# The last eight modulation units of the first expert stage wait for the gathered token rows

## Chip, cores, metric

One core of one Trainium2 chip runs the whole program. The metric is the device time of one execution in microseconds. The kernel before took 1124.46 us, the median of three runs (1124.06 to 1126.14).

## What is computed

One step of a two-layer trunk over 384 tokens of width 1024 (128 context tokens, 256 latent tokens). Layer 0 mixes with a convolution and differential attention, layer 1 with a Fourier transform. Each layer is followed by a mixture of 16 gated experts, two for each token. Every norm is modulated by shift, scale and gate rows, which are products of a conditioning vector and `w_mod`:

```python
def ada_params(cond, w_mod_l, b_mod_l):
    m = jax.nn.silu(cond) @ w_mod_l + b_mod_l
    return jnp.split(m, 6, axis=-1)

for l in range(DEPTH):
    hp = modulate(rms_norm(y_p, norm1_g[l]), sh1p, sc1p)
    ...
    op = fourier_mix(hp, w_fnet[j])          # layer 1
    y_p = y_p + g1p[:, None, :] * op
    y_p = y_p + g2p[:, None, :] * hier_moe(modulate(rms_norm(y_p, norm2_g[l]), sh2p, sc2p), *moe_args)
    ...                                      # y_s alike, with its own modulation
```

## The kernel before

The 384 tokens are three tiles (t = 0, 1, 2) of 128 rows. All engines run hand-written programs in a fixed order and meet at semaphores.

**Weights.** SyncE loads every weight unit (1 MB) into a ring of six buffers, `raw` (`load`, L300). Before a load it waits until the unit that is six places earlier in the ring is used up (`freed`, L293). For a modulation unit that is `s_plain`, counted up by TensorE when the unit has been multiplied; for all others it is `s_lo`, counted by VectorE when the unit has been split into a high and a low part. SyncE's order around the change: the last expert units, modulation units 40 to 45 (L362), a conditional part for over-full experts that isn't taken here, units 46 and 47 (L365), four `w_fnet` units (L368), then the expert units of layer 1. By the ring, unit 46 goes where unit 40 was and unit 47 where unit 41 was; the four `w_fnet` units follow on units 42 to 45, and the first two expert units of layer 1 on units 46 and 47.

**Modulation units.** There are 48 for the whole kernel. `plain(q, bank)` (L613) waits for unit q's load and multiplies it, eight matmuls that the profile shows as 16 records, into PSUM bank 7 (units 40 to 43) or 3 (44 to 47). Four units make one row set. On ScalarE, `rows(ci, bank)` (L1046) waits for the four, copies the sums out (L1051) and issues two DMAs to `modx` in DRAM (L1054). Rows 7 (units 40 to 43) and 8 (44 to 47) serve the norm in front of the second expert stage, through `finish(3)` on GpSimd.

**The end of an expert stage.** TensorE ends the last expert, ScalarE copies its result to `yrow`, and GpSimd scatters it to `ysl` in DRAM (L552). When all scatters have landed, GpSimd issues six gathers, two for each token tile (L573), each 0.5 MB; each tile has its semaphore `s_ga[t]`, which stands at 32 when both have landed. Behind the gathers GpSimd issues `load_par(2)`, two broadcasts of 1 MB for the next norm (L581), then, once the first tile has been added, the table `dftt` (L586), and once all tiles have been added the gate rows (L588). VectorE takes the tiles in turn, four operations each (L1696 to L1700).

**The start of layer 1.** ScalarE's order (L1193 to L1198) is: the router loads, `rows(7, 7)`, `rows(8, 3)`, then `squares(0)`, one square with a sum for each tile as soon as VectorE has added it (L1016), then the high parts of `w_fnet` units 0 to 2. GpSimd makes the root (L413, L414), VectorE the norm, two operations for each tile (L1457, L1459), then the low parts of `w_fnet`. TensorE's first matmuls of layer 1, `stage1` (L798), wait for the norm of all three tiles.

**TensorE's place for units 40 to 47** is L974, right behind the last expert of layer 0.

Of the kernel before, what the change touches and what calls it, by code (L numbers as in the profile page):

```python
# [19 lines left out]
TB = 3  # L20
# [99 lines left out]
def build(nc, x_prompt, x_sample, cache_k, cache_v, c, c_ctx, w_mod, b_mod, norm1_g, norm2_g, w_in_even,  # L120
# [8 lines left out]
    with ctx:  # L129
        def sem(name):  # L130
            return ctx.enter_context(nc.semaphore(name))
# [134 lines left out]
        s_ga, s_gu = [sem(f"pair_gathered{t}") for t in range(TB)], sem("pair_used")  # L266
# [329 lines left out]
        def _(pe):  # L596
# [16 lines left out]
            def plain(q, bank):  # L613


                r, kp = plain_ring(q), q % 4
                pe.wait_ge(s_raw[r % RAW], 16 * (r // RAW + 1))
                if q == 16:
                    pe.wait_ge(s_mrow, 3)
                if kp == 0 and q >= 20:  # L620
                    pe.wait_ge(s_pev, q // 4 - 4)
                w = raw[:, r % RAW, :].rearrange("p (k n) -> p k n", k=2)
                for k in range(2):
                    for j in range(4):
                        last = mm(ps[32 * j:32 * j + 32, bank, 0:256], cS[:, 2 * kp + k, :], w[:, k, 256 * j:256 * j + 256],
                                  kp + k == 0, kp + k == 4)
                last.then_inc(s_plain, 1)
# [49 lines left out]
            for l in range(2):  # L677
# [264 lines left out]
                with pe.If(cnt > 128):  # L942
                    for b in (1, 2):
                        with pe.Fori(0, NE) as e:
# [7 lines left out]
                            for u in range(6):  # L952
# [18 lines left out]
                                            last = mm(ps[:, 5 + o, :], hTo[:, kk, :], w[:, k, 512 * o:512 * o + 512], kk == 0, kk == 3)  # L971
                                last.then_inc(O["u"], 1)
                if l == 0:
                    for q in range(40, 48):  # L974
                        plain(q, (7, 3)[q // 44])

# [762 lines left out]
```

## Time and profile before

| | |
|---|---|
| median of the runs | 1124.46 us |
| profiled execution, its own time | 1122.3 us |
| its span on the core | 1120.5 us |
| mean granted clock of TensorE | 0.921 |
| TensorE busy with matmuls | 937.2 us (84%) |
| VectorE busy | 789.9 us (70%) |
| ScalarE busy | 605.3 us (54%) |
| GpSimd busy | 262.0 us (23%) |
| mean DMA rate | 280 GB/s |

All positions below are microseconds from the start of the span. The first expert stage ends on TensorE near 609 us, and layer 1's first matmul is at 654. A granted clock of 1.00 is 2.4 GHz and one of 0.50 is 1.2 GHz. In a line of the timeline the first number is the start, the second the length, and the brackets tell how long the engine had been idle and what ended the wait. A row of a stage gives its bounds, its length, the busy time (and instructions) of TensorE, its weight loads, VectorE, ScalarE and GpSimd, then the granted clock, the mean busy share of the DMA engines and GB/s. A row of a queue gives packets, MB and the share of 16 engines' time. A DMA-issuing instruction shows the time of its issue alone; the landing comes later.

### The profile page before, as it was taken

The page shows a single profiled execution, that of the slowest core. Times are in us where ns is not written, and L with a number is a line of the kernel's source. Part 1 is how long each engine was busy: PE and PEld are TensorE (multiplying, and loading weights), DVE is VectorE, ACT ScalarE, POOL GpSimd, SP SyncE. Part 2 cuts the span into 40 slices and gives each one's busy share as a digit, 9 for nine tenths or more (in the row PEclk, how much of TensorE's full clock was granted, in tenths as well). Part 3 has the DMA queues.
Part 4 walks back from the last instruction along what each step waited for, and adds up shares of the span by engine and source line. Part 5 has one row for each costly group of instructions (what it writes and reads, how often), then busy time and mean ns, then how long its engine had stood idle before and what let it go on. Part 6 is the DMA issues. An engine that isn't in the chain of part 4 may idle for free.

```text
span 1120.5 us, 14206 instructions
## 1 busy us (share of the span) xinstructions
PE 937.2 (84%) x5282; PEld 773.1 (69%) x5282; DVE 789.9 (70%) x775; ACT 605.3 (54%) x667; POOL 262.0 (23%) x235
## 2 busy tenths in 40 slices
PE   4799887595789999999999169956999999999950
PEld 2699844394578888888886035945888888888840
DVE  0688786635647989989894452455488989999826
ACT  1544355404047788787874132231478887887821
POOL 3258432301201121221221240012012121212123
PEclk9899989797799999999999579967999999999985
DMA  9956289951548999999998971232589999999814
GB/s 364 305 201 233 87 317 388 384 230 40 194 171 292 378 382 379 385 380 368 364 380 301 378 289 46 76 115 113 173 322 376 373 359 393 379 370 381 336 48 157
DMA packets 81950, 314.01 MB, mean 280 GB/s; under 512 B 16008, under 2 KB 34800, under 8 KB 57200
## 3 DMA queue, kind: packets, MB, share of 16 engines
q1 hardware_dynamic: 59840, 272.12, 65.5%
q0 software_dynamic: 16896, 39.13, 9.6%
q10 hardware_dynamic: 5168, 2.14, 0.7%
q8 instruction: 30, 0.49, 0.2%
q14 instruction: 16, 0.13, 0.0%
HBM read 307.42 MB, written 25.32 MB: 297 GB/s over the span
## 4 chain that ended last, share of the span: by engine, by line
PE 78%; DVE 8%; DMA 6%; ACT 4%; issue 2%; ACTq 1%; POOL 1%; SPq 0%; POOLq 0%; DVEq 0%
PE ps L598 74%; PE ps L859 2%; DMA raw<-in_w_mod 2%; PE ps L876 1%; DMA raw<-in_w_in_even 1%; DMA gb<-ysl,di 1%; DVE h L1457 1%; DVE h L1459 1%; DMA ysl<-yrow,gtab 1%; DVE hTl L1421 1%; DVE y L1700 1%; ACT h L1016 1%; ACTq L1054 1%; DVE gb L1697 0%; DVE gb L1699 0%
## 5 line engine op out<-in xcount | busy, mean ns | idle before, releaser
L1413 DVE TENSOR_TENSOR L<-raw,H 128x2048 fp32r<-128x2048 f32 x144 | 329.8, 2292 | 61.9 <-ACT H L1070 58.8
L598 PE MATMUL ps<-H,hTh 128*128 128x512 f32 (+1 forms) x912 | 327.3, 359 | 11.7 <-DVE hTl L1640 4.2
L1070 ACT ACTIVATE H<-raw 128x2048 fp32r<-128x2048 f32 x144 | 276.1, 1918 | 106.9 <-PE ps L598 106.9
L598 PE MATMUL ps<-L,hTh 128*128 128x512 f32 (+1 forms) x912 | 322.9, 354 | 0.0
L598 PE MATMUL ps<-H,hTl 128*128 128x512 f32 (+1 forms) x912 | 322.7, 354 | 0.0
L598 PEld LDWEIGHTS ps<-H,hTh 128*128 128x128 f32 x912 | 175.3, 192 | 35.2 <-DVE hTl L1640 4.5
L598 PEld LDWEIGHTS ps<-L,hTh 128*128 128x128 f32 x912 | 174.8, 192 | 23.1
L598 PEld LDWEIGHTS ps<-H,hTl 128*128 128x128 f32 x912 | 175.0, 192 | 21.3
L552 POOL DMA_INDIRECT ysl<-yrow,gtab x32 | 43.4, 1355 | 438.9 <-ACT yrow L1252 397.4
L1413 DVE TENSOR_TENSOR Lx<-raw,Hx 128x2048 fp32r<-128x2048 f32 x48 | 109.8, 2288 | 8.8 <-ACT Hx L1070 8.8
L1070 ACT ACTIVATE Hx<-raw 128x2048 fp32r<-128x2048 f32 x48 | 92.2, 1920 | 35.2 <-PE ps L598 35.2
L598 PE MATMUL ps<-Hx,hTh 128*128 128x512 f32 x192 | 76.1, 396 | 0.0
L1523 DVE SCALAR_TENSOR_TENSOR conv<-zpad,cw,conv 128x399 f32<-128x399 f32 x90 | 75.8, 894 | 0.4
L598 PE MATMUL ps<-raw,cS 128*32 128x256 f32 x768 | 53.8, 422 | 25.9 <-DMA raw<-in_w_mod 25.8
L545 POOL DMA_INDIRECT xg<-xs,gtab x28 | 64.5, 2302 | 46.8 <-PE ps L598 31.1
L598 PE MATMUL ps<-Lx,hTh 128*128 128x512 f32 x192 | 75.1, 391 | 0.0
L598 PE MATMUL ps<-Hx,hTl 128*128 128x512 f32 x192 | 74.9, 390 | 0.0
L1640 DVE TENSOR_TENSOR hTl<-ps,hTh 128x512 fp32r<-128x512 f32 x64 | 41.1, 683 | 30.0 <-ACT hTh L1233 30.0
L1233 ACT ACTIVATE hTh<-ps 128x512 fp32r<-128x512 f32 x64 | 34.5, 597 | 46.7 <-PE ps L598 46.7
L1009 ACT ACTIVATE H<-raw 128x2048 fp32r<-128x2048 f32 x18 | 34.0, 1908 | 47.1 <-PE ps L598 26.3
L598 PEld LDWEIGHTS ps<-raw,cS 128*32 128x32 f32 x768 | 23.5, 118 | 49.2 <-DMA raw<-in_w_mod 20.8
L482 POOL TENSOR_TENSOR conv<-conv,prod 128x399 f32<-128x399 f32 x30 | 40.9, 1363 | 62.4 <-ACT prod L1112 59.9
(238 smaller groups left out, 1163.5 us busy)
## 6 DMA issues: line engine op xcount, KB each, us to landing
raw<-in_w_gate_exp SPq DMA_DIRECT2D x64, 1024.0 KB, 7.0
raw<-in_w_up_exp SPq DMA_DIRECT2D x64, 1024.0 KB, 7.1
raw<-in_w_down_exp SPq DMA_DIRECT2D x64, 1024.0 KB, 8.0
raw<-in_w_mod SPq DMA_DIRECT2D x48, 1024.0 KB, 9.4
raw<-in_w_in_even SPq DMA_DIRECT2D x10, 1024.0 KB, 14.6
par<-modd POOLq DMA_DIRECT2D x10, 1024.0 KB, 11.3
raw<-in_w_out_even SPq DMA_DIRECT2D x4, 1024.0 KB, 12.5
raw<-in_w_fnet SPq DMA_DIRECT2D x4, 1024.0 KB, 18.2
```

Of the source, the lines that this page charges most:

```text
L482: nc.gpsimd.tensor_tensor(conv[:, 0, :], conv[:, 0, :], prod[:, tap % 2, :], ALU.add).then_inc(s_ptap, 1)
L545: pool.indirect_dma_start(out=(xg, xg1)[e % 2][:], out_offset=None, in_=xs, in_offset=bass.IndirectOffsetOnAxis(ap=gtab[:, e:e + 1], axis= ...
L552: pool.indirect_dma_start(out=ysl, out_offset=bass.IndirectOffsetOnAxis(ap=gtab[:, e:e + 1], axis=0), in_=yrow[:], in_offset=None, bounds_ ...
L598: return nc.tensor.matmul(out, a, b, start=start, stop=stop)
L859: last = nc.tensor.transpose(ps[:, k // 4, 128 * (k % 4):128 * (k % 4) + 128], v[:, k, :], ident)
L876: last = nc.tensor.transpose(ps[:, 4, 128 * k:128 * k + 128], v[:, k, :], ident)
L1009: nc.scalar.activation(H[:, g % SPL, :], raw[:, ring(g) % RAW, :], ACT.Copy).then_inc(s_hi, 1)
L1070: nc.scalar.activation(hi_lo(n, 1)[0][:, 0, :], raw[:, r % RAW, :], ACT.Copy).then_inc(s_hi, 1)
L1233: nc.scalar.activation(hTh[:, 4 * b:4 * b + 4, 128 * (e % 2):128 * (e % 2) + 128], ps[:, b, :].rearrange("p (k n) -> p k n", k=4), ACT.Cop ...
L1413: nc.vector.tensor_tensor(b[:, 0, :], raw[:, ring(base + n) % RAW, :], a[:, 0, :].bitcast(f32), ALU.subtract).then_inc(s_lo, 1)
L1523: ins = nc.vector.scalar_tensor_tensor(out=conv[:, cc, :], in0=src, scalar=cw[:, cc, tap:tap + 1], in1=conv[:, cc, :], op0=ALU.mult, op1=A ...
L1640: nc.vector.tensor_tensor(hTl[:, 4 * b:4 * b + 4, xc], ps[:, b, :].rearrange("p (k n) -> p k n", k=4), hTh[:, 4 * b:4 * b + 4, xc].bitcast ...
```

## The change

Before unit 40, TensorE waits in layer 0 until both gathers of each of the three token tiles have landed. Nothing else is changed.

```diff
@@ -971,6 +971,8 @@
                                             last = mm(ps[:, 5 + o, :], hTo[:, kk, :], w[:, k, 512 * o:512 * o + 512], kk == 0, kk == 3)
                                 last.then_inc(O["u"], 1)
                 if l == 0:
+                    for t in range(TB):
+                        pe.wait_ge(s_ga[t], 32)
                     for q in range(40, 48):
                         plain(q, (7, 3)[q // 44])
```

## Rows read from the trace of the kernel before

**Rows 1.** The chain of waits: start us, us, what; two stretches of layers 0 and 1.

```profile
611.29 7.84 DMA ysl<-yrow,gtab
...
630.45 0.76 DVE ga L1696
...
645.04 0.20 ACT h L1016
...
646.62 1.30 DVE h L1457
...
654.13 7.29 PE ps L598 x12
...
735.18 3.23 ACT h L1016 x6
```

**Rows 2.** The timeline of TensorE: the first six modulation units, and the last.

```profile
609.33 5.39 PE L598 MATMUL ps<-raw,cS 128*32 128x256 f32 x96
...
619.71 1.94 PE L598 MATMUL ps<-raw,cS 128*32 128x256 f32 x16 [1.71 <-DMA raw<-in_w_mod]
```

**Rows 3.** SyncE's issue for unit 46, and the landings of all `w_mod` loads.

```profile
610.46 0.38 SPq L306 DMA_DIRECT2D raw<-in_w_mod  x1
...
DMA to landing us min/median/max: 4.9/9.4/19.7
```

**Rows 4.** The timeline of ScalarE: rows 7 and 8, and the first square.

```profile
613.47 4.15 ACTq L1054 DMA_DIRECT2D modx<-mrow  x2
...
622.12 0.48 ACTq L1054 DMA_DIRECT2D modx<-mrow  x1
...
622.96 0.51 ACTq L1054 DMA_DIRECT2D modx<-mrow  x1
...
635.07 1.06 ACT L1016 ACTIVATE h<-y 128x1024 f32<-128x1024 f32 x1 [12.98 <-DVE y L1700]
```

**Rows 5.** The end of layer 1: chain, last gather, landings of `ysl` transfers, GpSimd's broadcast.

```profile
1082.66 3.15 DMA ysl<-yrow,gtab
...
1088.73 5.08 DMA gb<-ysl,di
...
1093.92 0.99 POOL L573 DMA_INDIRECT gb<-ysl,di  x1 [0.30 <-issue]
1094.90 0.62 POOL L583 DMA_DIRECT2D par<-in_final_norm_g  x1
...
DMA to landing us min/median/max: 3.1/5.1/6.4
...
par<-in_final_norm_g POOLq DMA_DIRECT2D x1, 512.0 KB, 6.5
```

**Rows 6.** Queues: SyncE's, GpSimd's in 619:634, ScalarE's in 611:619; stage 611:613.

```profile
q1 hardware_dynamic: 2828, 2.86, 60.3%
q0 software_dynamic: 685, 2.54, 43.5%
...
q10 hardware_dynamic: 1237, 0.03, 9.0%
...
611.00:613.00 2.00, 2.00 (x44) 1.17 (x36) 0.00 (x0) 0.00 (x0) 0.96 (x1) 1.00 0.75 160
```

**Rows 7.** The last expert's matmuls in the chain of layer 1, and a stage behind.

```profile
1075.09 5.70 PE ps L598 x24
...
1083.00:1084.00 1.00, 0.00 (x0) 0.00 (x0) 0.00 (x0) 0.00 (x0) 0.63 (x1) 0.50 0.00 0
```

**Rows 8.** The timeline of GpSimd in layer 0, behind the gathers.

```profile
628.49 1.55 POOL L430 DMA_DIRECT2D par<-modd  x2
635.34 0.56 POOL L586 DMA_DIRECT2D dftt<-in_dft  x1 [5.30 <-DVE y L1700]
```

**Rows 9.** The timeline of VectorE: all tiles added, and the splits of `w_fnet`.

```profile
644.12 0.06 DVE L1702 MEMSET rt<- 128x1 f32 x1
...
653.99 6.95 DVE L1403 TENSOR_TENSOR L<-raw,H 128x2048 fp32r<-128x2048 f32 x3
```

## What I expect the change to do

> **What bounds the kernel now.** I read the chain of waits first, in the stretch where the first expert stage ends and layer 1 begins. TensorE leaves the chain with the last expert's matmuls and comes back at 654.13. Between the two lie the last scatter to `ysl` (7.84 us from its issue), the gathers of the token rows (the first work of VectorE is 19.16 us behind the scatter's issue), three rounds of four VectorE operations, one square on ScalarE, the root on GpSimd and the six operations of the norm [rows 1]. So the stretch is bound by a small transfer, then by VectorE. TensorE has nothing to do there but the eight modulation units. Today it starts them at once: six in 5.39 us, and the last at 619.71, when its weights have come [rows 2]. They are far off the chain.
>
> The second view is that of the queues. Units 46 and 47 are not in SBUF when unit 40 starts: the ring has six buffers, and the first of their loads is issued at 610.46 [rows 3] and the other 0.9 us later, each just after unit 40 or 41 has been multiplied. ScalarE then copies the two sums out (rows 7 and 8) and sends them to DRAM, and only behind these does it take the squares of layer 1 [rows 4]. Today that costs nothing, since row 8 is out at 623.47 (622.96 + 0.51) and the first square waits for VectorE until 635.07. Here is what the change reaches: whatever delays unit 47 delays every square, and with it the root and the norm.
>
> **What the change removes.** No operation is removed. The loads of units 46 and 47, of the four `w_fnet` units and of two expert units move from beside the scatter and the gathers to behind them. What those transfers cost without the loads is shown by the end of layer 1, where the same code runs and no weights are left: the scatter takes 3.15 us in place of 7.84, the last of the six gathers is issued 11.26 us after the scatter (1093.92 - 1082.66), and no landing is over 6.4 us [rows 5]. The first VectorE operation starts 1088.73 + 5.08 + 0.11 = 1093.92 there, 11.26 us after the scatter, against 19.16 (630.45 - 611.29) here. That is a **gain of 7.9 us** at VectorE's first operation. The router's small loads are beside the scatter here and not in layer 1; their queue took 9.0% of 8 us [rows 6], 0.7 us, so I take 7.2. The four operations for each of three tiles (13.67 us, 630.45 to 644.12) would then end near 637 [rows 1, 9].
>
> **What the change adds.** I follow the eight units.
> 1. All three tiles are gathered at 611.29 + 11.26 + 6.4 + 0.7 = 629.7. With the median landing of 5.1 and no router loads it is 627.7, the lower bound.
> 2. Unit 40 starts then. TensorE has been idle since 609.3, and its clock is at the low level (1.2 GHz): in layer 1 it ended at 1080.79 (1075.09 + 5.70) and the granted clock was 0.50 from 1083 on [rows 7]. A unit of 16 matmul records took 1.94 us at that level, against 5.39 / 6 = 0.90 at the high one [rows 2]. Unit 40 is done at 631.6, unit 41 at 633.6.
> 3. SyncE issues the load of unit 46 at 631.8 and of unit 47 at 633.8 (0.2 us behind, as 610.46 is behind 609.33 + 0.90). In front of SyncE's wait for unit 40 nothing else is held; behind it are unit 47, `w_fnet` and the expert loads.
> 4. These two loads now meet GpSimd's transfers. `load_par(2)`, 2 x 1024 KB, is issued right behind the gathers, today at 628.49; `dftt`, 1152 KB, when the first tile is added, today at 635.34 [rows 8]; the gate, 1024 KB, when all are, which today is 644.12 [rows 9]. They follow VectorE and GpSimd, so all come some 7 us earlier (621.3, 628.1, 637). In layer 1 the gathers and 0.5 MB behind them were in 18.7 us after the scatter (1094.90 + 6.5) [rows 5], which is 630.7 here. At 0.39 MB/us until 632.8 another 0.8 MB go, so 3.3 - 0.5 - 0.8 = 2.0 MB are left, and 1.0 MB of the gate comes on top: SyncE's queue has company all the way. From 619 to 634, when both queues had work, SyncE's moved 2.86 MB and GpSimd's 2.54 MB in 15 us [rows 6], so SyncE gets 0.19 MB/us. First bytes come about 1 us after the issue (610.46; the DMA share of 611 to 613 is 0.75) [rows 6]. Units 46 and 47 are 2.1 MB: 632.8 + 11.0 = **643.8**. The bounds: the shortest landing of any `w_mod` load is 4.9 us, the longest 19.7 [rows 3], and without company the pair would need 2.1 / 0.38 = 5.5 us, to 638.3.
> 5. Unit 47 takes 1.94 us (TensorE idle since unit 46, some 5 us): 645.7. Row 8 costs ScalarE 1.8 us from the end of the unit (621.65) to the end of its second DMA issue (623.47) [rows 2, 4]: 647.6. Today's other pair of issues took 4.15 us, where this one took 1.35 (622.12 to 623.47) [rows 4], so up to 2.8 us more are possible.
> 6. Three squares back to back, 3.23 us [rows 1]: 650.8. Today only the last square remains by then. The root, from the end of the last square (645.24) to the norm (646.62), 1.38 us [rows 1]: 652.2.
>
> The norm starts at 652.2 in place of 646.62: **5.6 us later**. The 7.2 us gained at the gathers are lost, because ScalarE stands at row 8 while VectorE is done at 637.
>
> **What comes after.** VectorE's three splits of `w_fnet` take 6.95 us beside stage 1's 7.29 [rows 1, 9], in the same order, and shift with the norm. They need units 0 to 2 of `w_fnet`, which now queue behind 47: 2.1 + 3.15 MB on SyncE's queue and 3.0 on GpSimd's at 0.37 give 655, and ScalarE, at 1.91 us for each of its three (its row in the page's costliest groups), is ready for the last by 654.6; so the last high part comes at 657 and VectorE asks for it after 652.2 + 7.5 + 4.6 = 664. Covered, by 7 us. Had the cover gone, the delay would be ScalarE's split, 1.8 us each. Stage 1 starts at half clock before and after: the pause in front of it is 32 us now and 14 us then, and the clock had fallen 3 us after the last matmul [rows 7]. Were it warm, TensorE would save some 3 us of its 7.29, but VectorE's 6.95 would keep all but 0.3 of it. `finish(3)`, which needs row 8 in DRAM, feeds the second expert stage and has tens of us.
>
> A rule of the Trainium skill speaks against this change: "DMA: Bandwidth & Descriptors", in "Queues, rings and completion order", says that each DMA engine takes turns among the queues that have work, a packet at a time. The 2.86 and 2.54 MB of SyncE's and GpSimd's queues agree. By the rule unit 47 lands at about 643.8; if SyncE's queue came first it would be 638.3. None of the terms above needs the page.
>
> **Rivals.**
> - *A, the forecast, 70%:* unit 47's load, which can't start before the gathers have ended, sets the squares. +5.6 us; its own range is +2.3 (landing at 640.5) to +10.5 (landing 2 us later, and a row 8 that stalls 2.8).
> - *B, the loads have the engines nearly to themselves, 23%:* GpSimd's transfers are further on than I think and unit 47 lands near 638.3. It then meets a TensorE that is still fast (0.90), and the norm starts at 638.3 + 0.9 + 1.8 + 3.2 + 1.4 = 645.6, 1.0 us earlier than today: within 0.2%. For it speaks that the unit-46 load landed in under 7 us today; against it that GpSimd had little in flight then.
> - *C, faster, 4%:* the gathers' gain survives in part. Place: the wait of ScalarE at row 8. The norm starts 7.3 us after the landing of unit 47 when TensorE is fast, so C decides below a landing of 637.1 (2.2 us less than today's). That takes the lower bound of the gathers, 627.7, and the shortest landing: 627.7 + 3.9 + 0.2 + 4.9 = 636.7, norm at 644.0, -2.6 us. The full 7.2 us can't come, since the units can't start before all rows are in.
> - *D, much slower, 3%:* unit 47's load is also held by `w_fnet`, issued 2 us behind it, as today's 19.7 us landing shows is possible; +10.5 to +15 (633.8 + 19.7 + 8.4 = 661.9).
>
> **How the numbers follow.** The profiled execution took 1122.3 us (span 1120.5), so it would be 1127.9. The median of the runs is 1124.46, which gives 1130.1. The range takes in B and A but for their ends: 1123.3 to 1135.0. About 0.2% (2.2 us) is what a measurement here can tell from no change. Faster by more 4%, within 23%, slower 73%.
>
> **What would show it.** In the trace after: the scatter at 3.2 to 4 us and VectorE's first operation some 7 us earlier; unit 40 near 630 at about 1.9 us; TensorE waiting for the `w_mod` loads before units 46 and 47; VectorE's last addition near 637 and then a pause of VectorE of 15 us; the chain running over the `w_mod` load, row 8 and six records of squares. I am wrong if unit 47 lands before 640, if the gathers don't speed up (then it is slower still, by up to 7 us), or if the squares don't stand behind row 8.

## The result and the profile after

The changed kernel took 1131.05 us (median of 10 runs, 1128.9 to 1136.12) against 1124.54 before (10 runs): ratio 1.0063, 95% interval 1.0049 to 1.0078, so 5.5 to 8.8 us slower. The profiled execution took 1130.43 us, its span 1128.6.

The chain of waits of the changed kernel, in the stretch of [rows 1]:

```profile
613.20 2.92 DMA ysl<-yrow,gtab
...
621.90 6.41 DMA yrow<-ysl,di
628.30 2.72 issue
631.02 3.67 PE ps L598 x32
634.72 10.62 DMA raw<-in_w_mod
645.34 0.04 issue
645.38 1.98 PE ps L598 x16
647.38 0.39 ACT mrow L1053
...
648.63 5.15 DMA modx<-mrow
...
653.81 1.30 DVE h L1459
...
661.32 6.51 PE ps L598 x12
```

Before, this chain went from the gathers to VectorE's additions. Now it goes from the gathers to units 40 and 41 (the 2.72 us of "issue" fit the wait for the last gather, issued at 624.49), to the load of a modulation unit, to unit 47, to row 8 (`mrow`) and then to the norm. VectorE's additions are no longer in it. The timelines of TensorE, ScalarE, VectorE and GpSimd in the changed kernel show the same from the engines' side:

```profile
631.02 7.09 PE L598 MATMUL ps<-raw,cS 128*32 128x256 f32 x96 [19.72 <-issue]
641.67 1.94 PE L598 MATMUL ps<-raw,cS 128*32 128x256 f32 x16 [3.56 <-DMA raw<-in_w_mod]
645.38 1.94 PE L598 MATMUL ps<-raw,cS 128*32 128x256 f32 x16 [1.78 <-DMA raw<-in_w_mod]
...
647.38 0.38 ACT L1053 ACTIVATE mrow<-ps 128x256 f32<-128x256 f32 x1 [10.55 <-PE ps L598]
647.80 1.34 ACTq L1056 DMA_DIRECT2D modx<-mrow  x2
649.19 1.06 ACT L1018 ACTIVATE h<-y 128x1024 f32<-128x1024 f32 x1 [1.42 <-issue]
...
624.64 0.75 DVE L1698 TENSOR_SCALAR ga<-ga,rt 128x1024 f32<-128x1024 f32 x1 [21.19 <-DMA gb<-ysl,di]
...
638.30 0.06 DVE L1704 MEMSET rt<- 128x1 f32 x1
653.81 1.29 DVE L1459 SCALAR_TENSOR_TENSOR h<-y,small,par 128x1024 f32<-128x1024 f32 x1 [15.45 <-POOL small L414]
...
652.59 0.19 POOL L413 TENSOR_SCALAR small<-small 128x3 f32<-128x3 f32 x1 [13.24 <-ACT h L1018]
```

One link of the chain must not be taken at its word. It puts the norm down to row 8's transfer to DRAM (`modx`), which landed at 653.78, just ahead of it. The norm does not wait for that transfer: VectorE's timeline names GpSimd's root, GpSimd's names ScalarE's squares, and with the squares moved ahead of row 8 (below) the norm starts before unit 47 is even multiplied. The path from row 8 to the norm is the three squares (649.19) and the root (652.59).

VectorE has added all rows at 638.30 and then stands for 15.45 us. The first square starts 10.9 us after the last addition, right behind the two DMA issues of row 8.

All positions from here on are counted from the last scatter of layer 0 (611.29 before, 613.20 after), because executions differ ahead of it by up to 5.6 us (611.29 to 616.89), about as much as this change is worth. `P` is the buffer into which ScalarE and VectorE copy the results of stage 1, and the projection is the product with `w_fnet` behind it. "Split 3" is VectorE's split of `w_fnet` unit 3, the first one within the projection; up to there the kernels compared do the same work. The ratio is taken against runs of the kernel before that were made beside those of the row.

| kernel | first VectorE operation | all added | unit 47 starts | norm | stage 1 | first copy into P (ACT) | split 3 | time, us | ratio to before |
|---|---|---|---|---|---|---|---|---|---|
| before | 19.16 | 32.83 | 8.42 | 35.33 | 42.84 | 50.15 | 97.92 | 1124.5 | 1 |
| changed | 11.44 | 25.10 | 32.18 | 40.61 | 48.12 | 54.65 | 102.41 | 1131.05 | 1.0063 |
| waits behind unit 47 | 19.60 | 33.25 | 8.96 | 35.76 | 43.57 | 50.65 | 98.39 | 1125.76 | 1.0004 |
| changed, squares first | 11.60 | 25.26 | 32.09 | 27.77 | 35.28 | 44.56 | 96.67 | 1124.18 | 0.9990 |
| before, `w_fnet` held | 16.83 | 30.71 | 8.64 | 33.21 | 40.72 | 47.26 | 95.01 | 1122.09 | 0.9976 |
| before, squares first | 19.14 | 32.79 | 8.92 | 35.30 | 42.81 | 49.94 | 97.69 | 1124.22 | 0.9991 |
| waits ahead of unit 42 | 16.64 | 30.31 | (23.37, units 42 to 47) | 37.32 | 44.83 | 51.00 | 99.04 | 1127.45 | 1.0026 |
| loads held, units at once | 12.36 | 26.02 | 32.71 | 41.14 | 48.65 | 56.27 | 104.04 | 1129.22 | 1.0044 |
| all moved, waits on SyncE | 12.59 | 26.25 | 33.05 | 28.76 | 36.27 | 43.29 | 91.05 | 1116.46 | 0.9931 |
| before, splits moved | 19.54 | 33.20 | 8.95 | 35.71 | 43.22 | 50.34 | 98.11 | 1124.14 | 0.9999 |
| all moved, waits on TensorE | 11.59 | 25.25 | 33.68 | 27.76 | 36.17 | 43.20 | 90.95 | 1116.69 | 0.9938 |

In the two kernels with everything moved, split 3 has the same place in VectorE's order. The times follow split 3: in every row the two differences from before lie within some 2.6 us of each other.

### The profile page after: what moved, and what is told of

It reads as the page before. It is cut to its first block, busy times and chain, and to the rows that moved or that the text cites. A ratio compares the mean times of both kernels' runs of the same rounds, so it can differ in the third digit from the quotient of the medians.

```text
span 1128.6 us, 14207 instructions
## 1 busy us (share of the span) xinstructions
PE 945.0 (84%) x5282; PEld 776.1 (69%) x5282; DVE 789.7 (70%) x775; ACT 605.5 (54%) x667; POOL 264.3 (23%) x235
## 4 chain that ended last, share of the span: by engine, by line
PE 79%; DVE 6%; DMA 6%; ACT 4%; issue 2%; ACTq 1%; POOL 0%; SPq 0%; POOLq 0%; DVEq 0%
PE ps L598 74%; DMA raw<-in_w_mod 3%; PE ps L859 2%; PE ps L876 1%; DMA raw<-in_w_in_even 1%; DVE h L1459 1%; DVE h L1461 1%; ACTq L1056 1%; ACT h L1018 1%; DMA yrow<-ysl,di 1%; DVE hTl L1423 1%; DMA ysl<-yrow,gtab 1%; DMA gb<-ysl,di 0%; DMA modx<-mrow 0%; ACT prod L1114 0%
## 5 line engine op out<-in xcount | busy, mean ns | idle before, releaser
L598 PE MATMUL ps<-H,hTh 128*128 128x512 f32 (+1 forms) x912 | 327.4, 359 | 11.5 <-DVE hTl L1642 4.2
L598 PE MATMUL ps<-raw,cS 128*32 128x256 f32 x768 | 57.6, 446 | 46.2 <-DMA raw<-in_w_mod 26.5
```

What stands on the lines that cost most here:

```text
L598: return nc.tensor.matmul(out, a, b, start=start, stop=stop)
```

## The experiments

### Is it the place of the waits, or their presence?

```diff
                 if l == 0:
-                    for t in range(TB):
-                        pe.wait_ge(s_ga[t], 32)
                     for q in range(40, 48):
                         plain(q, (7, 3)[q // 44])
+                    for t in range(TB):
+                        pe.wait_ge(s_ga[t], 32)
```

> The three added waits stand behind unit 47 instead of ahead of unit 40, so that TensorE has the same instructions but does the eight units at once. My theory (the place of the waits costs the time, through unit 47): no change against the kernel before, within 0.2% (1124.5 us +- 2), the norm of layer 1 about 35.3 us behind the last scatter of layer 0, as before. Rival (the extra instructions or a shift of the program's code cost time by themselves, since the changed kernel also reached the last scatter 1.9 us later than before, ahead of the change): 1.5 to 3 us slower than before and the last scatter at 613 instead of 611.

Measured: 1125.76 us, ratio 1.0004 (0.9990 to 1.0018), norm at 35.76. The waits as such cost nothing that can be measured. In this execution, too, the last scatter came at 613.43, so half of the rival's mark was met; but the time wasn't, and other kernels without any wait on TensorE have it at 611.5 to 613.4. The later scatter is no mark of the change.

### Do the squares behind row 8 turn the gain into a loss?

On the changed kernel, and the same move on the kernel before:

```diff
                     router_in(1)
+                    squares(0)
                     rows(7, 7)
                     rows(8, 3)
-                    squares(0)
```

> The changed kernel, with ScalarE's three squares of layer 1 put ahead of rows 7 and 8. My theory (the squares stood behind row 8, and that alone turned the gain of the gathers into a loss): the norm starts some 27.8 us behind the scatter (40.6 in the changed kernel, 35.3 before), stage 1 at 35 to 36. Then the next thing is late: w_fnet unit 2, which lands near 43, so the first copies into P come at about 47.5 instead of 54.65 (changed) and 50.15 (before). Time 1121.5 us, 2 to 5 us below the kernel before, 7 to 10 below the changed one. Rival (the norm waits for its modulation rows or for something else than row 8): the norm stays above 35 us and the time above 1127.

> The kernel before, with only the squares put ahead of rows 7 and 8. My theory: in the kernel before row 8 is out 11.6 us before the first square can start, so the order costs nothing there: within 0.2% of before, perhaps up to 2 us slower since row 8, which TensorE's stage 1 waits for, now comes behind the last square (about 34 us behind the scatter instead of 12), still ahead of stage 1 at 42.8. Rival (the order of squares and rows is worth something by itself): 2 us or more faster than before.

Measured: on the changed kernel the norm came at 27.77 in place of 40.61, as expected to 0.1 us, and 6.9 us came back in the median (1124.18 against 1131.05; the two medians come from different sets of runs). On the kernel before the move did nothing (0.9991, 0.9974 to 1.0008). So the whole loss at the norm, and the gain of the gathers on top, hung on ScalarE's order. But the time expected, 2 to 5 us below before, was not reached: 0.9990 (0.9970 to 1.0009). The norm was 7.6 us earlier than before and split 3 only 1.25. ScalarE's timeline of this kernel, in the splits of `w_fnet`, says where it went:

```profile
653.59 1.91 ACT L1011 ACTIVATE H<-raw 128x2048 fp32r<-128x2048 f32 x1 [2.23 <-DMA raw<-in_w_fnet]
656.61 1.91 ACT L1011 ACTIVATE H<-raw 128x2048 fp32r<-128x2048 f32 x1 [1.11 <-DMA raw<-in_w_fnet]
659.64 1.91 ACT L1011 ACTIVATE H<-raw 128x2048 fp32r<-128x2048 f32 x1 [1.12 <-DMA raw<-in_w_fnet]
```

and its chain of waits has the load in it:

```profile
645.80 13.82 DMA raw<-in_w_fnet
659.61 0.02 issue
659.64 1.92 ACT H L1011
661.55 0.02 issue
661.58 2.29 DVE L L1405
663.87 0.68 DVE P L1619 x2
```

The splits of `w_fnet` units 0 to 2 stand ahead of the copies into P, each now waits for its load, and TensorE waits for the copies: ScalarE's came at 44.56, VectorE's, behind its own splits, at 46.9 (663.79). Its timeline shows a second cost:

```profile
652.17 6.28 PE L598 MATMUL ps<-dftt,h 128*128 128x256 f32 x12 [1.26 <-DVE h L1461]
664.68 6.83 PE L598 MATMUL ps<-dftt,h 128*128 128x256 f32 x12 [6.24 <-DVE P L1619]
```

The second group starts 47.8 behind the scatter, 3.5 us earlier than before (662.58, which is 51.3) and not 7.6: 4.1 us went to the late loads. It takes 6.83 us, where the kernel before took 4.57: 2.3 us more, since in the pause of 6.24 us the granted clock had gone from 1.00 (660 to 662) to 0.50 (664 to 668). Together these are the 6.3 us that didn't come through.

### Which loads have to be kept away from the gathers?

On the kernel before, SyncE waits ahead of `w_fnet` only:

```diff
                     mod_loads(46, 48)
+                    for t in range(TB):
+                        sp.wait_ge(s_ga[t], 32)
                     wfn = w_fnet[0].rearrange("(k p) n -> p k n", p=128)
```

> The kernel before with its modulation units at once; only SyncE waits for the gathers, behind the loads of units 46 and 47 and ahead of the four w_fnet loads. My theory: most of the gain at the gathers comes from keeping w_fnet and the expert loads away, VectorE's first operation comes 13 to 15 us behind the scatter (19.16 before, 11.44 changed), row 8 is long out, the norm starts at about 30 us. w_fnet unit 2 lands near 38, the first copies into P come near 45 (50.15 before). Time 1119.5 us, 3 to 6 below the kernel before. Rival (the two loads of units 46 and 47 are what slows the scatter and the gathers): first operation at 17 to 19 us, time within 2 us of before.

Measured: 1122.09 us, 0.9976 (0.9960 to 0.9992), faster than before as forecast, but by 2.3 us (2.7 by the ratio) and not by 3 to 6. The first operation came at 16.83, not at 13 to 15, nearer to the rival than to my expectation: of the 7.7 us between 19.16 and 11.44, keeping away `w_fnet` and the expert loads gives 2.3. Keeping away units 46 and 47 as well gives 4.5 of the rest (12.36, in the kernel with the loads held below); the last 0.9 came only where the matmuls waited too. The shares had been misjudged. The gain came through to split 3 (95.01, 2.9 us earlier).

### The loads of units 46 and 47, or the waiting of the matmuls?

First the waits two units later on TensorE, so that the two loads go out at once; then the waits on SyncE ahead of these two loads, and none on TensorE:

```diff
                     for q in range(40, 48):
+                        if q == 42:
+                            for t in range(TB):
+                                pe.wait_ge(s_ga[t], 32)
                         plain(q, (7, 3)[q // 44])
```

> The changed kernel with the three waits two units later: units 40 and 41 run at once, so the loads of units 46 and 47 are issued at once, and only units 42 to 47 wait for the gathers. All positions are behind the last scatter. My theory (the load of unit 47, which can't be issued before unit 41 is done, is the larger part of the loss): the pair of loads slows the gathers as in the kernel where only w_fnet was held back (VectorE's first operation at 16.8), the last rows come at 23, six units take 7.1, row 8 is out at 32, the norm starts at 36.5 (35.3 before, 40.6 changed). Time 1125.5 us, 1 above before, 5 to 6 below the changed kernel. Rival (it is the waiting of the matmuls, not of the loads): norm above 39, time above 1129.

```diff
                 if l == 0:
+                    for t in range(TB):
+                        sp.wait_ge(s_ga[t], 32)
                     mod_loads(46, 48)
```

> The kernel before, with the waits for the gathers on SyncE ahead of the loads of units 46 and 47, and none on TensorE: units 40 to 45 run at once, 46 and 47 and everything behind them on SyncE's queue come after the gathers. My theory: the gathers are as fast as in the changed kernel (first operation at 11.5 behind the scatter), the two loads are issued near 18 and the second lands near 29.5 against 32.1 in the changed kernel; row 8 is out at 33, the norm starts at 38 (35.3 before, 40.6 changed). Time 1127 us, 2 to 3 above before. Rival (TensorE's cold units 40 to 45 are the loss, the loads are not): norm at 35 or earlier, time at or below before.

Measured for the first: norm at 37.32 (expected 36.5), 1127.45 us (expected 1125.5), 1.0026 (1.0010 to 1.0043). The norm is 3.3 us earlier than in the changed kernel although all rows are in 5.6 us later (23.37 against 17.82): from there to the norm it is 14.0 us in place of 22.8. Measured for the second: norm at 41.14, later than in the changed kernel, though units 40 to 45 were done before the scatter; 1129.22 us (expected 1127), 1.0044 (1.0029 to 1.0059). The cold matmuls, those at the low clock, therefore aren't the loss; the load of unit 47 is. But I had expected the norm at 38, and VectorE's first operation at 11.5 (it came at 12.36; the scatter took 3.53 us against 2.92). SyncE's second issue ended at 632.05, 19.8 behind the scatter, where the changed kernel's ended at 635.08 (21.9): 2.1 us earlier, and yet unit 47 landed no earlier (32.7 against 32.1). With the units done, all of `w_fnet` was issued right behind, but that moved little: until unit 47 landed (631.2 to 645.0) SyncE's queue moved 2.44 MB, of which units 46 and 47 are 2.10 (what the queue moved where they were alone, below), and GpSimd's 3.26 MB. Issued earlier, the two loads met more of GpSimd's transfers; why that cost the whole 2.1 us, no run here isolates. SyncE's timeline of the loads-held kernel, and of the changed one:

```profile
631.16 0.89 SPq L306 DMA_DIRECT2D raw<-in_w_mod  x2
632.11 17.59 SPq L306 DMA_DIRECT2D raw<-in_w_fnet  x4
```

```profile
633.01 2.07 SPq L306 DMA_DIRECT2D raw<-in_w_mod  x2
635.58 14.33 SPq L306 DMA_DIRECT2D raw<-in_w_fnet  x4
```

### What takes the 10.6 us of unit 47's load?

Three variants of the changed kernel, each executed once: GpSimd's transfers behind the gathers held until unit 47 is done; SyncE's `w_fnet` loads held until then; both.

```diff
                 if l == 0:
+                    pool.wait_ge(s_plain, 48)
                     pool.wait_ge(s_mdone, 32)
                     load_par(2)
```
```diff
                     mod_loads(46, 48)
+                    sp.wait_ge(s_plain, 48)
                     wfn = w_fnet[0].rearrange("(k p) n -> p k n", p=128)
```

> The changed kernel, with GpSimd's transfers behind the gathers (two broadcasts of the modulation rows, the dft table and the gate rows) held until unit 47 is done. It shows what the company of these transfers costs the load of unit 47; the norm itself now has to wait for the broadcasts and isn't compared. My theory (the two queues share the engines about evenly): the load of unit 47, issued at 21.5 behind the scatter, lands at 27 to 28 instead of 32.1. Rival (the landing is set by the load's own latency or by the w_fnet loads behind it on the same queue): it lands at 31 or later. The broadcasts are then issued near 30 and land near 40, the norm starts there, the time is 1129 to 1134 us.

> The changed kernel with SyncE issuing the w_fnet loads only after unit 47 is done. With GpSimd's transfers held, unit 47 had landed at 29.1 behind the scatter instead of 32.1. Theory one (w_fnet loads on the same queue, issued 0.9 us behind, also take from it): it lands at 29 to 30. Theory two (only GpSimd's queue takes from it): it lands at 32. The norm starts 8.4 us behind the landing in either case: 37.5 to 38.5, or 40.6.

> The changed kernel with both GpSimd's transfers and the w_fnet loads held until unit 47 is done, so that units 46 and 47 have the DMA engines to themselves. The load of unit 47 is issued near 21.5 behind the scatter. Theory one (bandwidth alone sets it): it lands at 26.5 to 27, some 5.5 us after its issue, as the shortest w_mod load of the kernel before (4.9). Theory two (something else delays a load here): above 28. The norm waits for the broadcasts then and isn't compared.

| company of units 46 and 47 | issue | lands | from issue |
|---|---|---|---|
| both (changed kernel) | 634.72 | 645.34 | 10.6 us |
| GpSimd's only | 637.13 | 648.5 | 11.4 us |
| `w_fnet` only | 635.01 | 642.9 | 7.9 us |
| none | 635.38 | 642.7 | 7.3 us |

The landings of the `w_mod` loads in that stretch, which are units 46 and 47 alone, for the second, third and fourth row of the table in that order (the largest is unit 47's):

```profile
DMA to landing us min/median/max: 9.0/10.2/11.4
```
```profile
DMA to landing us min/median/max: 5.2/6.5/7.9
```
```profile
DMA to landing us min/median/max: 5.1/6.2/7.3
```

GpSimd's transfers cost unit 47 some 3 to 4 us (10.6 against 7.9, 11.4 against 7.3). The `w_fnet` loads issued behind it on its own queue cost it nothing that these single executions show (7.9 against 7.3, and 10.6 against 11.4 the other way round). Single executions spread by more than that: with both companions and the two loads issued 1.3 to 1.7 us apart, the same load took 10.3 us (changed, squares first), 10.6 and 12.4 us (all moved, waits on TensorE); issued 0.4 us apart, in the two kernels with the waits on SyncE, 13.4 and 13.7 us. All of these are well above the two without GpSimd's transfers. With GpSimd's transfers held, unit 47 landed at 29.1 behind the scatter, between the 27 to 28 of my theory and the 31 of the rival: the company is a part of the landing, and the load's own time is the larger part. With `w_fnet` held it landed at 33.8 (its units had started 0.9 us later), by theory two; with both held at 29.0, above the 28 of theory two: alone, the load took 7.3 us and not 5.5. The norm with GpSimd's transfers held came at 44.21, 4 us later than expected, behind its broadcasts; that kernel is slower for that reason (1135.43 us) and says nothing of the change. The other two took 1133.05 and 1134.22 us, likewise with transfers held back that the next work needs.

### Can the gain of the gathers be kept?

Two moves together: the squares first, as above, and each split of `w_fnet` units 0 to 2 behind the copies into P of its round, on ScalarE and VectorE (ScalarE shown):

```diff
                     for q in range(4):
                         act.wait_ge(s_s1, q + 1)
                         ...
                         if q:
                             f_hi(q - 1)
+                        if q < SPL:
+                            split(WF + q)
                     f_hi(3)
```

with the loop of three splits ahead of it taken out. Once with the waits on SyncE (ahead of units 46 and 47), once with those of the change on TensorE, and the moved splits alone on the kernel before:

> The waits for the gathers on SyncE, ahead of units 46 and 47, as in the run with the loads held; the squares ahead of rows 7 and 8; and the splits of w_fnet units 0 to 2 one by one behind the copies into P of stage 1, instead of all three ahead of the first copy. My theory: with the squares first, the norm comes at 27.8 behind the scatter and stage 1 at 35.3; in the run with the squares first alone, TensorE then lost 6.2 us to the copies that stood behind the split of w_fnet unit 2, and 2.3 us more because its clock had fallen. With the splits moved the first copies into P come at about 42.5 (50.15 before), and the projection starts at 79 to 80 (86.7 before). Time 1117.5 us, 6 to 8 below before. Rival (some later stage, the load of w_fnet unit 3 or of the expert units, takes it back): within 3 us of before.

> The changed kernel with its waits left on TensorE, the squares ahead of rows 7 and 8, and the splits moved behind the copies into P. My theory: it is as good as the kernel with the waits on SyncE, since the norm starts at 27.8 behind the scatter and unit 47 is done by 34.2, ahead of the end of the norm at 35.2; the first copies into P come near 42. Time 1116.5 us, within 1.5 of the kernel with the waits on SyncE. Rival (TensorE must be free of the units early, and the waits on TensorE are bad in themselves): 1120 us or more.

> The kernel before, with only the splits of w_fnet units 0 to 2 moved behind the copies into P. My theory: there the three splits of VectorE (6.95 us) lie beside the first stage 1 matmuls (7.29 us), so the move gives at most 0.5 us: within 0.2% of before. Rival (the move is what made the kernel with everything moved 8 us faster): 1120 us or less.

Measured: 1116.46 us, 0.9931 (0.9917 to 0.9944), with the waits on SyncE; 1116.69 us, 0.9938 (0.9918 to 0.9957), on TensorE; 1124.14 us, 0.9999 (0.9984 to 1.0014), for the moved splits alone. Both combined kernels are 7 to 8 us faster than before and 14 us faster than the changed one. The chain of the first has what it had before, only earlier:

```profile
612.36 3.91 DMA ysl<-yrow,gtab
...
619.44 5.41 DMA gb<-ysl,di
...
641.12 1.30 DVE h L1459
...
648.63 7.00 PE ps L600 x12
...
656.79 33.81 PE ps L600 x100
```

So the gain of 7 us at the gathers is real, and the squares' place and the splits' place each stood in its way; each of these moves alone is worth nothing on the kernel before. Both moves together without the waits were not run. Where the waits stand, on TensorE or on SyncE, makes no difference to the time (1116.69 and 1116.46 us) once nothing on ScalarE waits for unit 47 ahead of the squares.

Unit 47 is not off the path for good, though. `stage1` waits for row 8's copy (`pe.wait_ge(s_pev, 9)`) as well as for the norm. With the waits on TensorE, unit 47 was done at 35.6 and not at 34.2, as had been expected; stage 1 came at 36.17, 8.4 us behind the start of the norm in place of 7.5, and the chain of that kernel goes from unit 47's load (12.35 us) over unit 47 straight to stage 1. About 0.9 us is lost there, and an earlier norm alone would gain nothing more.

## Why the prediction was right

The forecast was +5.6 us by the mechanism of rival A; measured +6.5 in the medians, and +5.28 at the norm. The mechanism was the forecast one; that unit 47 landed within 0.4 us of the forecast was in part luck (step 4). By its steps:

- **The gain at the gathers** was put at 7.2 to 7.9 us by the end of layer 1 [rows 5]. It was 7.72 (19.16 to 11.44), and the scatter took 2.92 us, against 3.15 there and 7.84 before. Of the 0.7 us for the router's loads 0.2 was seen: 11.44 against the 11.26 of layer 1. VectorE's additions ended at 25.1, as forecast (25.6).
- **Step 1**, all rows in at 18.4 behind the scatter: 17.82.
- **Step 2**, two units of 1.94 us at the low clock: 3.67 us for the two, and 7.09 for the six, since the clock rose near the end of the first two (0.50 in 633 to 634, 1.00 from 635 on). Right.
- **Step 3**, the loads issued at 20.5 and 22.5: 19.81 and 21.52. One unit apart, each behind the unit whose buffer it takes.
- **Step 4**, unit 47 in at 32.5: 32.14. The landing was right, its parts were not. From 634.7 to 645.4 the two queues moved

```profile
q1 hardware_dynamic: 775, 2.33, 55.2%
q0 software_dynamic: 365, 2.00, 45.8%
```

  in the changed kernel: nearly even shares of the bytes, as [rows 6] had them. The rule of the Trainium skill in "DMA: Bandwidth & Descriptors", section "Queues, rings and completion order", that an engine takes turns among the queues with work, agrees with this in the bytes. The packets that the profile counts are far from even (775 and 365 here, 2828 and 685 in [rows 6]), and in the kernel with the loads held GpSimd's queue moved 3.26 MB to SyncE's 2.44, so these rows don't show that the shares are always even. The rate was 408 GB/s and not the 365 of [rows 6], so the even share was 0.22 MB/us instead of 0.19. From the issue of unit 46 to the landing of unit 47 the sum had 12.0 us (631.8 to 643.8), 6.5 for the two loads alone and 5.5 for the company. Measured were 12.3 us (633.01 to 645.34): 9.0 alone (in the kernel where they were alone) and 3.3 for the company. The loads alone were too cheap by 2.5 us, the sharing too dear by 2.2, and that the two errors offset each other is luck. The sum also set GpSimd's broadcasts at 621.3, 10.0 behind the scatter and ahead of the last gather, behind which they are issued; they came at 12.3. Since GpSimd's queue had work up to the landing, that changed nothing.
- **Step 5**, unit 47 cold, and row 8: 1.94 us and, from 647.32 to 649.14, 1.8. The stall of up to 2.8 us at the DMA issues didn't come.
- **Step 6**, squares and root: the norm came 4.6 us after the first square's start (649.19 to 653.81), forecast 4.6.
- **What comes after** was forecast to shift with the norm. Stage 1 did, by 5.28 (42.84 to 48.12). Split 3 shifted by 4.49: TensorE's first twelve matmuls of stage 1 took 6.49 us in place of 7.28, since the clock rose earlier in them: it was 0.88 in 665 to 666, 4 us behind their start, and before 0.68 in 659 to 660, 5 us behind it. That `w_fnet` unit 2 was covered was right for this kernel and not with much to spare: with the norm 13 us earlier it became the bound.

One sign was not met as it was written: the chain shows no records of squares but the landing of `modx`, for the reason given with the chain above.

The rivals: B and C needed unit 47 to land 5 to 6 us earlier. Even with the engines to itself it landed at 29.0, 3.2 us earlier than in the changed kernel, so neither would have come about. D's mechanism, `w_fnet` taking from unit 47, had little room: of the 2.33 MB that SyncE's queue had moved when unit 47 landed, units 46 and 47 are 2.10, so `w_fnet` had 0.23 MB, which at 408 GB/s is an estimated 0.6 us.

What isn't settled is the rest of the difference. The medians differ by 6.5 us (5.5 to 8.8), and the trace shows 4.5 to 5.3 in the stretch that the change touches. The spans of the two profiled executions differ by 8.1: 1.9 ahead of the last scatter of layer 0, 4.5 to split 3, and 1.7 in the second expert stage. The first of these can't come from the change; whether the last has anything to do with it, the runs don't tell (last section). One profiled execution of each kernel is too few for it.

## What to carry to other kernels

A load ring turns a wait on the consumer into a wait on the producer: holding eight units held the loads of the last two, since their buffers were the first two's, and a full load time came on top. Before work "with slack" is moved behind a wait, look at what stands behind its result in each engine's fixed order; here three squares stood behind a copy whose result only later work needed. And when a gain from less contention is real but vanishes, free what is late next, one after another: here two moves that are each worth nothing on the kernel before were, together with the waits, worth 7 to 8 us.

## What was not expected of the hardware

**An expert stage has more than one length, and the clock alone doesn't tell which.** The tables of the gathers' indices (`gtab`) are written at 300.5 in the kernel before and at 300.8 in the changed one; the last scatter follows 310.8 us later in the one and 312.4 in the other, though both run the same code there. The rows of the two kernels, before and changed, for what writes or reads `gtab` (first and last start of the two writes):

```profile
L1384 DVE TENSOR_TENSOR gtab<-rt,cst x2: 211/212/213, 300.5 to 771.8; 128x51 int32<-128x51 f32 x2
```
```profile
L1386 DVE TENSOR_TENSOR gtab<-rt,cst x2: 212/212/213, 300.8 to 778.3; 128x51 int32<-128x51 f32 x2
```

Stages of 1 us in that stretch, of the kernel before and then of the changed one (the granted clock is the third number from the right):

```profile
310.00:311.00 1.00, 1.00 (x5) 0.82 (x6) 1.00 (x1) 0.00 (x0) 0.00 (x0) 1.00 0.39 156
```
```profile
310.00:311.00 1.00, 0.88 (x2) 0.73 (x3) 1.00 (x2) 0.00 (x0) 0.00 (x0) 0.63 0.69 279
311.00:312.00 1.00, 1.00 (x4) 0.76 (x3) 1.00 (x1) 0.00 (x0) 0.00 (x0) 0.50 0.00 0
```

TensorE waits shortly near the start of the stage. Behind that wait the clock fell to its low level (1.2 GHz) in the changed kernel and stayed high in the kernel before, and one is led to call that the 1.6 us. Other executions forbid it. With `w_fnet` held, where the tables are written at 302.6, the clock fell likewise:

```profile
312.60:313.60 1.00, 1.00 (x6) 0.77 (x5) 1.00 (x1) 0.00 (x0) 0.00 (x0) 0.88 0.01 4
313.60:314.60 1.00, 1.00 (x4) 0.81 (x3) 0.47 (x1) 0.00 (x0) 0.53 (x1) 0.50 0.00 0
```

and stayed low as long as in the changed kernel, but the stage took 310.8 us. From `gtab` to the last scatter of layer 0 the fourteen profiled executions took 310.7 to 310.9 us in ten cases, 311.4 in one, and 312.4 in three (changed, waits behind unit 47, changed with squares first). The kernels with the waits ahead of unit 42 and with all moved have waits of the change on TensorE too and took 310.8, so it isn't these. For the second expert stage it was 310.9 before, 312.4 in the changed kernel, but also 312.4 in the faster kernel with `w_fnet` held and 310.8 in the one with the waits behind unit 47.

What does go along with the length is the moment of the fall. Worked out from stages of 1 us behind the tables, over both layers of all fourteen: in the five stages of 312.4 us the clock fell 9.5 to 9.9 us behind the tables; in the eighteen of 310.7 to 310.9 it fell 10.1 to 10.8 us behind them, or (three times) not at all; in the one of 311.4 at 10.5; in the four of 311.6 to 311.7 it fell at 7.8 to 7.9 and stayed low about twice as long. What the early fall meets in the stage was not looked into, and whether it is the cause wasn't tested.

**A 1 MB load took 7.3 us with only another load beside it**, issued 1.7 us ahead, and that other one 5.1 us (one execution). Stages of 1 us in the kernel where units 46 and 47 were alone:

```profile
637.00:638.00 1.00, 1.00 (x23) 0.54 (x17) 0.97 (x2) 0.00 (x0) 0.00 (x0) 0.95 1.19 414
638.00:639.00 1.00, 1.00 (x24) 0.65 (x20) 1.00 (x1) 0.38 (x1) 0.00 (x0) 1.00 0.94 250
639.00:640.00 1.00, 1.00 (x28) 0.59 (x23) 0.12 (x2) 0.00 (x0) 0.00 (x0) 1.00 0.89 311
```

The rate falls from 414 to 250 and 311 GB/s (last number) while the engines stay busy to 0.94 and 0.89. Why is open. The first bytes are late, too: in the changed kernel unit 46 was issued at 633.01, and SyncE's queue shows no packet from 633.0 to 634.6, while GpSimd's moved 0.68 MB; the prediction had 1 us.
